# The first four weight units of a decoder layer, walked together by contraction tile

## The diff under test

Units 0 to 3 are laid out anew on the host: the buffer's half `k % 2` of ring slot `k // 2` holds contraction tile k of all four units (a piece, 128 x 512). SP issues piece k just ahead of x tile k. ACT and DVE split piece k, then enter x tile k, and square and accumulate an earlier tile in the same turn. TensorE takes, for each k, the four units' tiles into banks 0, 2, 1, 3. The column sums follow, then half of unit 4, the broadcast, the other half, and unit 5; these two write banks 4 and 5. The gating of the first blocks waits until the first four units are done, and the splits of units 4 and 5 move from the gating loop to the start.

```diff
-                if k == 0:
-                    load_half(sp, wf1[1], 1, 0)
...
+                if k:
+                    load_piece(sp, k)
                 sp.dma_start(hres[:, k, :], x[:, k, :]).then_inc(S[f"x{k}"], 16)
...
+            def first_units():
+                for k in range(KD):
+                    pe.wait_ge(S["lo_ready" if k % 2 else "first_lo"], k // 2 + 1)
+                    pe.wait_ge(S["xl_ready"], entered(0, 0, k))
+                    for c, dst in enumerate((0, 2, 1, 3)):
+                        w = slice(P * c, P * c + P)
+                        mm = s3(pe, piece(whi, k)[:, w], piece(wlo, k)[:, w], xh[:, k, :], xl[:, k, :],
+                                psum[:, dst, :], k == 0, k == KD - 1)
+                    if k % 2:
+                        mm.then_inc(S["unit_used"], 1)
...
-            first_units(0, 0, (0, 2))
-            unit8(2, psum[:, 1, :])
-            unit8(3, psum[:, 3, :], range(1))
+            first_units()
             pe.wait_ge(S["cst_landed"], 16)
             sum_columns(pe, PRE1)
-            unit8(3, psum[:, 3, :], range(1, 3))
+            unit8(4, psum[:, W1_BANK(2, 0), :], range(4))
             broadcast(pe, PRE1)
-            unit8(3, psum[:, 3, :], range(3, KD))
-            for j in range(2, NJ):
+            unit8(4, psum[:, W1_BANK(2, 0), :], range(4, KD))
+            unit8(5, psum[:, W1_BANK(2, 1), :])
+            for j in range(3, NJ):
...
             for k in range(KD):
+                piece_hi(act, k)
                 enter_act(act, 0, k)
...
+                if k:
+                    square(act, PRE1, k - 1, hres[:, k - 1, :])
+            split_hi(act, RING)
+            square(act, PRE1, KD - 1, hres[:, KD - 1, :])
+            split_hi(act, RING + 1)
...
             for k in range(KD):
+                piece_lo(dve, k)
                 enter_dve(dve, 0, k)
...
+                if k > 1:
+                    accumulate(dve, PRE1, k - 2)
+            accumulate(dve, PRE1, KD - 2)
+            split_lo(dve, RING)
+            accumulate(dve, PRE1, KD - 1)
+            split_lo(dve, RING + 1)
             invert(dve, PRE1)
             dve.wait_ge(S["rsb_ready"], 1)
             for j in range(NJ):
                 c = j % 2
-                dve.wait_ge(S["unit_used"], 2 * j + 1)
+                dve.wait_ge(S["unit_used"], max(RING, 2 * j + 1))
...
+        units[:RING] = units[:RING].reshape(RING, P, KD, P).transpose(1, 2, 0, 3).reshape(P, RING, UNIT).transpose(1, 0, 2)
```

More of the change, by code:

```diff
@@ L248, in gains @@
         return gain[:, COLS[name]:COLS[name] + n]
-    sems = ("blank_ready first0 first1 first_hi first_lo raw0 raw1 raw2 raw3 cols_landed cst_landed hi_ready "
+    sems = ("blank_ready first0 first1 first2 first3 first_hi first_lo raw0 raw1 raw2 raw3 cols_landed cst_landed hi_ready "
             "lo_ready unit_used x0 x1 x2 x3 x4 x5 x6 x7 xh_ready xl_ready sq_ready acc_ready col_ready "
@@ L298, in load, with piece, load_piece, piece_hi @@
         e.dma_start(raw[n0 % RING][:], src).then_inc(S[f"raw{n0 % RING}"], 16)
[L301 to L314, removed]
+    def piece(ring, k):
+        return ring[k // 2][:, RING * P * (k % 2):RING * P * (k % 2 + 1)]
+    def load_piece(e, k):
+        e.dma_start(piece(raw, k), wf1[k // 2][:, RING * P * (k % 2):RING * P * (k % 2 + 1)]).then_inc(
+            S[f"raw{k // 2}" if k % 2 else f"first{k // 2}"], 16)
+    def piece_hi(e, k):
+        e.wait_ge(S[f"raw{k // 2}" if k % 2 else f"first{k // 2}"], 16)
+        e.activation(piece(whi, k), piece(raw, k), ACT.Copy).then_inc(S["hi_ready" if k % 2 else "first_hi"], 1)
+    def piece_lo(e, k):
+        e.wait_ge(S["hi_ready" if k % 2 else "first_hi"], k // 2 + 1)
+        e.tensor_tensor(piece(wlo, k), piece(raw, k), piece(whi, k).bitcast(F32),
+                        ALU.subtract).then_inc(S["lo_ready" if k % 2 else "first_lo"], 1)
     def split_hi(e, n0):
@@ L463, in last_out, with W1_BANK @@
         e.activation(fo[:, KD - 1, t], src, ACT.Copy, scale=g("post1", KD - 1)).then_inc(S["f_copied"], 1)
-    SPLIT_AT = (1, 5)
+    def W1_BANK(j, up):
+        return 4 + up if j == 2 else j % 2 + 2 * up
     SUM_AT, CAST_AT = (1, 3), (4, 6)
@@ L473, in _ @@
         def _(sp):
-            load_half(sp, wf1[0], 0, 0)
+            load_piece(sp, 0)
             sp.dma_start(gain[:], cols).then_inc(S["cols_landed"], 16)
             for k in range(KD):
+                if k:
+                    load_piece(sp, k)
                 sp.dma_start(hres[:, k, :], x[:, k, :]).then_inc(S[f"x{k}"], 16)
-                if k == 0:
-                    load_half(sp, wf1[1], 1, 0)
[L481 to L484, removed]
             sp.dma_start(cst[:], consts).then_inc(S["cst_landed"], 16)
-            load(sp, wf1[3], 3)
             sp.dma_start(posi[:], pos).then_inc(S["pos_landed"], 16)
@@ L543, in _, with mixer_units @@
         def _(pe):
[L545 to L549, removed]
+            def first_units():
[8 more added lines that the diff above has]
+                        mm.then_inc(S["unit_used"], 1)
+            def mixer_units(n0, banks):
+                for half in range(2):
+                    t = HALVES[half]
+                    lags = [LAG if half == 0 and c == 2 else 0 for c in range(len(banks))]
                     for step in range(KD + max(lags)):
                         if step < KD:
-                            pe.wait_ge(S["xl_ready"], entered(s, half, step))
+                            pe.wait_ge(S["xl_ready"], entered(1, half, step))
                         for c, dst in enumerate(banks):
@@ L556, in first_units @@
                                 continue
-                            if s == 0 and k == 0:
-                                pe.wait_ge(S["first_lo"], n0 + c + 1)
-                            if k == (0 if s else KD // 2) and half == 0:
+                            if k == 0 and half == 0:
                                 pe.wait_ge(S["lo_ready"], n0 + c + 1)
@@ L562, in first_units @@
                             mm = s3(pe, hi, lo, xh[:, k, t], xl[:, k, t], psum[:, dst, t], k == 0, k == KD - 1)
-                            if k == KD - 1 and (half or not s):
+                            if k == KD - 1 and half:
                                 mm.then_inc(S["unit_used"], 1)
-                        if s and step == SUM_AT[half]:
+                        if step == SUM_AT[half]:
                             sum_columns(pe, (POST1 + 1, PREM)[half])
-                        if s and step == CAST_AT[half]:
+                        if step == CAST_AT[half]:
                             broadcast(pe, (POST1 + 1, PREM)[half])
@@ L582, in _ @@
                 pe.matmul(psum[:, BC, 0:P], rsb[:, 0:P], rsb[:, 0:P], start=True, stop=True)
-            first_units(0, 0, (0, 2))
-            unit8(2, psum[:, 1, :])
-            unit8(3, psum[:, 3, :], range(1))
+            first_units()
             pe.wait_ge(S["cst_landed"], 16)
             sum_columns(pe, PRE1)
-            unit8(3, psum[:, 3, :], range(1, 3))
+            unit8(4, psum[:, W1_BANK(2, 0), :], range(4))
             broadcast(pe, PRE1)
-            unit8(3, psum[:, 3, :], range(3, KD))
-            for j in range(2, NJ):
+            unit8(4, psum[:, W1_BANK(2, 0), :], range(4, KD))
+            unit8(5, psum[:, W1_BANK(2, 1), :])
+            for j in range(3, NJ):
                 for up, done in enumerate(("gs_ready", "a_ready")):
                     pe.wait_ge(S[done], j - 1)
-                    unit8(2 * j + up, psum[:, j % 2 + 2 * up, :])
+                    unit8(2 * j + up, psum[:, W1_BANK(j, up), :])
             nb = W1_UNITS
@@ L634, in project @@
                 unit8(UNIT_OF[name], of(name), ks)
-            first_units(1, UM, (0, 1, 2))
+            mixer_units(UM, (0, 1, 2))
             pe.wait_ge(S["fs_ready"], 2 * KD)
@@ L938, in _ @@
         def _(act):
-            split_hi_half(act, 0, 0)
             for k in range(KD):
+                piece_hi(act, k)
                 enter_act(act, 0, k)
[L943 to L951, removed]
+                if k:
[3 more added lines that the diff above has]
+            split_hi(act, RING + 1)
             preload(act, ACT.Sqrt)
@@ L957, in _ @@
                 c = j % 2
-                split_hi(act, 4 + 2 * j)
+                if j:
+                    split_hi(act, 4 + 2 * j)
                 act.wait_ge(S["gs_ready"], j + 1)
                 act.activation(sq[c][:], sq[c][:], ACT.Silu).then_inc(S["silu_ready"], 1)
-                split_hi(act, 5 + 2 * j)
+                if j:
+                    split_hi(act, 5 + 2 * j)
                 act.wait_ge(S["a_ready"], j + 1)
@@ L1174, in rotation_angle @@
                 link(dve.tensor_scalar(a, a, 3.1415925, -3.1415925, ALU.min, ALU.max))
-            split_lo_half(dve, 0, 0)
             for k in range(KD):
+                piece_lo(dve, k)
                 enter_dve(dve, 0, k)
[L1180 to L1188, removed]
+                if k > 1:
```

(15 more changed lines are left out.)

## The program it belongs to

```python
f = _swiglu(_rmsnorm(h, ffn1_pre_w[l]), ffn1_w1[l], ffn1_w2[l])
h = h + 0.5 * _rmsnorm(f, ffn1_post_w[l])
m = _token_mixer(_rmsnorm(h, mix_pre_w[l]), ...)
h = h + _rmsnorm(m, mix_post_w[l])
f = _swiglu(_rmsnorm(h, ffn2_pre_w[l]), ffn2_w1[l], ffn2_w2[l])
return h + 0.5 * _rmsnorm(f, ffn2_post_w[l])

def _swiglu(x, w1, w2):
    gate, up = jnp.split(x @ w1, 2, axis=-1)
    return (jax.nn.silu(gate) * up) @ w2
```

## Baseline

| | |
|---|---|
| median of 3 timed runs | 622.3 us (595.53 to 664.23) |
| time of the profiled execution | 593.34 us |
| its span on the slowest core (core 3) | 591.6 us |
| spans of the 8 cores | 584.8 to 591.6 us |
| PE busy | 564.4 us (95%) |
| DVE, ACT, POOL busy | 247.7, 188.9, 82.2 us (42%, 32%, 14%) |
| granted clock of TensorE, by core | 0.992 to 0.997 |
| chain that ended last | PE 78%, DVE 9%, DMA 8%, ACT 2%, SPq 2%, issue 1% |

### One profiled run, no edit

The page is one execution under the profiler, slowest core; times in us unless marked ns, Lnnn a source line. Parts: engine busy times, 40 slices in busy tenths (PEclk is TensorE's granted clock), DMA queues, the critical chain, the costliest instruction groups (busy, mean ns, idle before and its releaser), DMA issues.

```text
span 591.6 us, 6828 instructions; the slowest of 8 cores (584.8 to 591.6 us)
## 1 busy us (share of the span) xinstructions
PE 564.4 (95%) x2801; PEld 424.5 (72%) x2801; DVE 247.7 (42%) x351; ACT 188.9 (32%) x292; POOL 82.2 (14%) x56
## 2 busy tenths in 40 slices
PE   8899999999999999999999999889999999999665
PEld 8688888888888888888888889887756566533211
DVE  3755443443344334422656522894860354200001
ACT  4753332233233223322222223465440255110010
POOL 0022111121121121110000000476330200000000
PEclk9999999999999999999999999999999999999999
DMA  8835223323322332333142432794899999999994
GB/s 195 232 116 166 78 102 107 98 80 106 107 82 96 106 106 76 105 107 107 71 140 75 121 98 68 179 329 151 260 317 270 337 326 292 341 315 316 299 348 185
DMA packets 22783, 103.69 MB, mean 175 GB/s; under 512 B 2656, under 2 KB 3040, under 8 KB 16992
## 3 DMA queue, kind: packets, MB, share of 16 engines
q1 hardware_dynamic: 22752, 103.25, 55.4%
HBM read 102.98 MB, written 0.26 MB: 175 GB/s over the span
## 4 chain that ended last, share of the span: by engine, by line
PE 78%; DVE 9%; DMA 8%; ACT 2%; SPq 2%; issue 1%; DVEq 0%; ACTq 0%
PE psum L263 22%; PE psum L265 21%; PE psum L264 21%; DMA wring<-w_own 6%; PE psum L912 5%; PE psum L684 3%; DMA raw<-w_ffn 2%; PE psum L839 2%; DVE xl L455 2%; DVE hres L1228 2%; SPq L478 1%; DVE av L1274 1%; DVE fo L1222 1%; PE psum L930 1%; PE psum L821 1%
## 5 line engine op out<-in xcount | busy, mean ns | idle before, releaser
L263 PE MATMUL psum<-xh,whi 128*128 128x512 f32 (+1 forms) x416 | 159.8, 384 | 4.5 <-DVE xl L455 3.0
L264 PE MATMUL psum<-xl,whi 128*128 128x512 f32 (+1 forms) x416 | 157.5, 379 | 0.0
L265 PE MATMUL psum<-xh,wlo 128*128 128x512 f32 (+1 forms) x416 | 157.5, 379 | 0.0
L322 ACT ACTIVATE whi<-raw 128x1024 fp32r<-128x1024 f32 x77 | 81.4, 1059 | 201.7 <-PE psum L265 201.1
L328 DVE TENSOR_TENSOR wlo<-raw,whi 128x1024 fp32r<-128x1024 f32 x67 | 81.9, 1224 | 54.1 <-ACT whi L322 53.9
L263 PEld LDWEIGHTS psum<-xh,whi 128*128 128x128 f32 x416 | 78.9, 190 | 21.1 <-DVE xl L455 4.6
L265 PEld LDWEIGHTS psum<-xh,wlo 128*128 128x128 f32 x416 | 79.0, 190 | 14.4
L264 PEld LDWEIGHTS psum<-xl,whi 128*128 128x128 f32 x416 | 78.9, 190 | 14.4 <-issue 0.2
L263 PE MATMUL psum<-ah,whi 128*128 128x512 f32 (+1 forms) x198 | 73.3, 370 | 0.0
L265 PE MATMUL psum<-ah,wlo 128*128 128x512 f32 (+1 forms) x198 | 72.7, 367 | 0.0
L264 PE MATMUL psum<-al,whi 128*128 128x512 f32 (+1 forms) x198 | 72.1, 364 | 0.0
(11 more groups left out here) (212 smaller groups left out, 499.2 us busy)
## 6 DMA issues: line engine op xcount, KB each, us to landing
wring<-w_own SPq DMA_DIRECT2D x45, 1024.0 KB, 16.9
raw<-w_ffn SPq DMA_DIRECT2D x66, 512.0 KB, 3.4
wring<-w_own SPq DMA_DIRECT2D x8, 768.0 KB, 19.2
raw<-w_kv SPq DMA_DIRECT2D x11, 512.0 KB, 3.4
wring<-w_own SPq DMA_DIRECT2D x4, 640.0 KB, 8.6
hres<-x_t SPq DMA_DIRECT2D x8, 256.0 KB, 8.0
wring<-w_own SPq DMA_DIRECT2D x3, 512.0 KB, 28.2
raw<-w_ffn SPq DMA_DIRECT2D x4, 256.0 KB, 8.0
```

Source lines behind the costliest of these rows:

```text
L263: e.matmul(dst, lhs_hi, rhs_hi, start=start, stop=False, skip_group_check=True)
L264: e.matmul(dst, lhs_hi, rhs_lo, start=False, stop=False, skip_group_check=True)
L265: return e.matmul(dst, lhs_lo, rhs_hi, start=False, stop=stop, skip_group_check=True)
L322: e.activation(whi[n0 % RING][:], raw[n0 % RING][:], ACT.Copy).then_inc(S["hi_ready"], 1)
```

## A guess before measuring

The prediction took TensorE to bound the kernel, with only the start loose. From 593.3 us it took off 2.9 us of idle time and added 0.4 us for a stall: about 591 us, range 586 to 622.

## Timing with the edit

The kernel now needs 0.56% less time.

| | before | after |
|---|---|---|
| median of the timed runs compared | 608.91 us (594.65 to 664.23, 4 runs) | 591.9 us (591.37 to 634.37, 4 runs) |
| ratio after to before | | 0.9944, 95% interval 0.992 to 0.9968 |
| time of the profiled execution | 593.34 us | 591.37 us |
| spans of the 8 cores | 584.8 to 591.6 us | 585.4 to 589.6 us |
| chain that ended last | PE 78%, DVE 9%, DMA 8% | PE 79%, DMA 10%, DVE 9% |

The kernel is 0.56% faster (0.32% to 0.80%), about 3.3 us: within 2%, but beyond the uncertainty. On the side of before, the ratio rests on two runs, 594.65 and 595.53 us; the two profiled executions lie only 1.97 us apart. The quotient of the two medians is not the effect: some executions of both kernels had cores with a lower granted clock, and the ratio leaves those out.

The account below looks back on a forecast made before the run.

Parts of the forecast that it names:

- Main cause: Start, units 0 to 3: with 12 matmuls (2.7 us) per pair of transfers (1.8 us), TensorE should never wait after the warm-up.
- All of the idle time lies on the path: Start to mixer: all 2.9 us of TensorE idle time count toward the kernel's time, since TensorE then runs without gaps.
- The idle time of 2.9 us: Between warm-up end (10.45 us) and unit 2 (24.20 us): 48 matmuls need 10.8 us, leaving about 2.9 us idle.
- A stall of 0 to 1 us at unit 6, taken as 0.4 us: Behind the four-unit walk: gating starts about 2.5 us later, so TensorE likely waits 0 to 1 us for unit 6's split.
- The sum: Whole kernel: 593.3 - 2.9 + 0.4, about 591 us, 0.4% less.
- No change at 2%: Whole kernel: time stays within 2%, chance 0.91.
- The rival (transfers at 128 GB/s): Start: TensorE waits at every x tile, walk ends about 8 us later, kernel 601 us; slower by over 2%: chance 0.05.

## Looking back

### Why the prediction was right in kind and short in size

**Main cause: right.** TensorE waited at the start, for the most part for transfers, because walking two units it used up an x tile with six matmuls (1.4 us), faster than the tiles and the first weights came. The change lets each 256 KB x tile, together with a 256 KB piece of weights, feed 12 matmuls (2.7 us), and the waits go. From the first product to the first product with the second matrix all eight cores now take 241.33 to 241.36 us; before they took 241.46 to 245.00, 1.96 us more on average. With the transfers of the changed kernel put back in the old order, six of eight cores had no wait, the mean was 241.73 us and the ratio 0.9959. Moving unit 2's transfer forward in the narrow walk made it slower (1.0031). So the wide walk, with the layout and the order of splits that belong to it, carries about four fifths of the gain in this stretch (1.57 of 1.96 us, from one profile each) and the order of the transfers the rest. What the layout and the splits bring by themselves is open: on two cores of before the split of unit 2 stood behind 1.13 us of squares on ACT, with no wait for its weights.

**All of the idle time lies on the path: right.** The prediction argued that a TensorE without gaps follows until the mixer, and that the end would therefore come earlier by the same amount. Holding the start of the changed kernel back by 3.0 us moved the second matrix by 3.0 us and the ratio, in another set of runs, from 0.9944 to 1.0005, that is 0.6% or 3.6 us with an uncertainty of about 1.5 us. Against the changed kernel with its transfers in the old order, timed in the same set, the second matrix came 2.9 us later and the end 2.7 us. The part behind it does not absorb such a shift.

**The idle time of 2.9 us: right for the slowest core, too much for the others.** It was counted on core 3 alone, by the matmuls between the warm-up's end and unit 2. Against the 241.35 us of the kernel after, core 3 had lost 3.15 us, core 0 only 0.1. The idle times that the timeline prints add up to just 2.2 us on core 3: counting matmuls against the pace found what they left out. Cores 3, 5 and 7 of before lost most, with 2.5 to 3.65 us, and are among the four with the longest spans; that the time, set by the slowest core, therefore gains more than the mean of 1.96 us is likely but not shown.

**A stall of 0 to 1 us at unit 6, taken as 0.4 us: the step that failed.** The prediction expected units 0 to 3 to end together, the gating to start about 2.5 us later and TensorE then to wait for the split of unit 6. No core stalls there. The chain from the first gating product to the split of unit 6 was taken at the 7.5 us that it had before. It took 6.65 us on core 2, from 37.60 to 44.25, since the splits of units 4 and 5 (1.2 us each on DVE) no longer stand in it; part of what they leave free goes into DVE's waits for POOL (2.14 us) and ACT (0.70 us). Unit 6's first product comes at 44.98, so 0.7 us is left over, although the gating started 3.1 us later. The prediction did not name what this rests on, the two extra banks, which give TensorE units 4 and 5 to do meanwhile. Without them the stretch to the second matrix took 246.07 us on average, 4.7 us more.

**The sum, and where it started: the second weak step.** Forecast was 0.4% less, from 593.3 to 591 us; measured is 0.56% less (0.32% to 0.80%), about 3.3 us against 2.5. "No change at 2%" holds. The sum started from one profiled execution, 593.3 us, and not from the median of 622.3 us that stood on record. The two runs of before that the ratio rests on took 594.65 and 595.53 us, so the start was 1.3 to 2.2 us low for them; this partly makes up for the gain that was taken 0.8 us too small, and the 0.9 us between the forecast of 591 and the measured median of 591.9 us is in part luck. Read against the medians of before, 622.3 and later 608.91 us, the forecast would promise 5% or 3%, which neither its sum nor the kernel shows.

**The rival (transfers at 128 GB/s): did not come about.** At 128 GB/s a pair of transfers would take 4.1 us and the kernel 601 us. That rate was read from the first 8 us of the kernel before. From 16 to 24 us core 2 of the changed kernel moved 348 GB/s, and the data's lead over TensorE grew from 1.5 to 5.8 us along the walk.

### What to carry to other kernels

When a stage starts on data that are still arriving, widen what each arriving tile feeds until the matmuls per tile take longer than the tile's transfer; here the order of the transfers brought the smaller part. Then look behind the stage: finishing several units at once delays everything that reads them, and TensorE needs that much other work and free banks at hand. Judge such a change by a stretch of the trace with the same work on all cores (here good to 0.03 us), not by the end, which scatters by 4 us, and count matmuls against their pace instead of adding up the reported waits.

### What the runs showed of the hardware

A wait of one to two microseconds can cost more than itself, when the granted clock falls behind it. With unit 2's transfer moved forward in the narrow walk, this came after waits of 1.95 and 1.79 us on two cores; without the two extra banks, after 1.29 and 1.41 us with a short broadcast between them, on all eight cores. The 128x512 matmuls then started 0.43 us apart instead of 0.23, at a granted clock of about 0.5, which is the lower level of 1.2 GHz, and some 3 to 4 us later the clock was full again; on each of three cores where the starts were counted this cost 1.7 us. The length of one wait does not decide it: with the wide walk and the old order of transfers, core 6 waited 1.98 us and stayed at 1.00 (16 to 24 us), and the waits of the kernel before (0.64, 0.16 and 1.41 us on core 3) left the clock at 1.00 too. The Trainium skill's "TensorE: Matmul & The Clock Gate", in its section "Wait — 56ns, not 53.3ns?", gives a start-to-start of 426.7 ns for N = 512 while the array is cold, and 215.7 ns once warm. The trace agrees with the first (0.43 us) and shows 0.23 us for the second.

The start of the transfers is slow on every core: 95 to 141 GB/s over the first 8 us in the kernel before, then 256 to 356 GB/s over the next 8. Here the warm-up matmuls cover the first 8 us; behind them TensorE still waited for its first x tile on two cores of before, 0.36 us on core 4 and 1.04 us on core 6.
